# Two K tiles of the second z unit moved in between the small matmuls of the SSD stage

## What was changed

K tile 0 of unit `U_Z + 1` is issued after the products of B and C and ahead of the sums under the masks; K tile 1 between these sums and the decay sums of the running streams. The wait for ScalarE's emptying of the tail transposes now stands ahead of K tile 0. In the loop, unit `U_Z + 1` starts at K tile 2. The matmuls are the same, in number and in shape.

```diff
         last.then_inc(cb_done, 1)
 
 
+        pe.wait_ge(tail_done, 1)
+        unit(U_Z + 1, 0, hn_hi, hn_lo, lambda k: None, ks=(0,))
         pe.wait_ge(wd_ready, 1)
-        pe.wait_ge(tail_done, 1)
         nh = TT * HEADS
         np_ = ST * HEADS
         for q, mask in enumerate((upto, after)):
             mm(pC[:, q * nh:q * nh + np_], mask[:, 0, :], dt_a[:, 0:np_], start=True, stop=True)
             mm(pC[:, q * nh + np_:(q + 1) * nh], mask[:, 1, :], dt_a[:, np_:nh], start=True, stop=True)
         mm(pC[:, 2 * nh:3 * nh], ones[:, :], dt_a[:, :], start=True, stop=True)
+        unit(U_Z + 1, 0, hn_hi, hn_lo, lambda k: None, ks=(1,))
         for j in range(HP):
             last = mm(pC[:, 3 * nh + j * DEC_BATCH:3 * nh + (j + 1) * DEC_BATCH],
                       gd[:, :, :].rearrange("p a b -> p (a b)")[:, j * P:(j + 1) * P], stream_of[:, :],
@@ -1368,7 +1370,7 @@
                         seg(LAST_P)
                 elif k == YO_AT and s + 1 == LAST_P:
                     carried(LAST_P)
-            unit(U_Z + s + 1, 0, hn_hi, hn_lo, inner)
+            unit(U_Z + s + 1, 0, hn_hi, hn_lo, inner, ks=range(0 if s else 2, KD))
         seg(LAST_P + 1)
         within(LAST_P)
         step_state(LAST_P)
```

## The computation

```python
def hybrid_mixer(h, ...):
    proj = h @ w_in
    u, v, z, xbc, dt_raw = jnp.split(proj, [s1, s2, s3, s4], axis=-1)
    xbc_c, conv_new = causal_conv(xbc, conv0, conv_w, conv_b)
    xs, bm, cm = jnp.split(xbc_c, ...)
    dt = jax.nn.softplus(dt_raw + dt_bias)
    y, ssm_new = ssd_scan(xs, dt, -jnp.exp(a_log), bm, cm, ssm0)
    y = (y + d_skip[:, None] * xs).reshape(bsz, t_len, SSD_WIDTH) * jax.nn.silu(z)
    ...

def ssd_scan(x, dt, a, bm, cm, h0):
    a_cum = jnp.cumsum(dtr * a, axis=2)
    decay = jnp.exp(jnp.where(mask, seg, -jnp.inf))      # seg: differences of a_cum
    cb = jnp.einsum('bclgn,bcsgn->bcgls', cr, br)
    y_diag = jnp.einsum('bcgls,bcghls,bcsghp->bclghp', cb, decay, xdt)
    decay_states = jnp.exp(a_cum[:, :, -1:] - a_cum)
    states = jnp.einsum('bcsgn,bcsgh,bcsghp->bcghpn', br, decay_states, xdt)
    ...
```

## The kernel as it stood

| | |
|---|---|
| median of 3 runs | 1442.93 us (1442.92 to 1444.68) |
| profiled execution | 1445.51 us, span 1443.9 us |
| granted TensorE clock, mean of the span | 0.998 |
| TensorE busy | 1422.3 us, 99% |
| VectorE busy | 1014.5 us, 70% |
| ScalarE busy | 663.6 us, 46% |
| share of TensorE in the chain that ended last | 92% |

### Its profile

The page is one execution under the profiler, slowest core; times in us unless marked ns, Lnnn a source line. Parts: engine busy times, 40 slices in busy tenths (PEclk is TensorE's granted clock), DMA queues, the critical chain, the costliest instruction groups (busy, mean ns, idle before and its releaser), DMA issues.

```text
span 1443.9 us, 25671 instructions
## 1 busy us (share of the span) xinstructions
PE 1422.3 (99%) x10202; PEld 1372.2 (95%) x10202; DVE 1014.5 (70%) x1742; ACT 663.6 (46%) x1186; POOL 71.5 (5%) x121
## 2 busy tenths in 40 slices
PE   7999999999999999999999999999999999999998
PEld 6899999999999999999789999998999999999997
DVE  5767677676776776667886567557767676767776
ACT  5543525253435444666825453226425253444354
POOL 3100000000000130000100000004000000000001
PEclk9999999999999999999999999999999999999999
DMA  9752434444344612231362222444324233231222
GB/s 319 213 187 61 159 105 146 117 147 147 110 139 132 184 30 74 74 93 54 98 187 77 67 73 63 133 143 122 110 56 143 67 88 88 71 105 52 81 74 74
DMA packets 219564, 161.02 MB, mean 112 GB/s; under 512 B 6858, under 2 KB 204678, under 8 KB 219458
## 3 DMA queue, kind: packets, MB, share of 16 engines
q1 hardware_dynamic: 217490, 153.89, 35.7%
q0 software_dynamic: 1696, 5.56, 1.3%
q10 hardware_dynamic: 272, 0.10, 0.0%
HBM read 151.50 MB, written 8.03 MB: 110 GB/s over the span
## 4 chain that ended last, share of the span: by engine, by line
PE 92%; DVE 3%; DMA 2%; ACT 1%; POOL 1%; issue 1%; SPq 0%; DVEq 0%; ACTq 0%; POOLq 0%
PE acc L864 25%; PE acc L1196 19%; PE pC L1087 18%; PE acc L1087 14%; PE acc L1075 4%; PE pB L986 2%; PE acc L1145 2%; PE pC L1336 1%; DMA ada_raw<-in_w_ada 1%; DMA raw<-in_ffn_w 1%; PE pB L945 1%; PE pB L1321 1%; PE pC L1471 1%; PE pC L1355 1%; PE acc L881 0%
## 5 line engine op out<-in xcount | busy, mean ns | idle before, releaser
L1569 ACT ACTIVATE slot<-raw 128x512 fp32r<-128x512 f32 (+1 forms) x310 | 189.7, 616 | 239.4 <-PE acc L1196 137.8
L2142 DVE TENSOR_TENSOR slot<-raw,slot 128x512 fp32r<-128x512 f32 (+1 forms) x310 | 208.6, 677 | 53.8 <-ACT slot L1569 51.3
L1196 PE MATMUL acc<-hid_hi,slot 128*128 128x320 f32 x1240 | 238.5, 310 | 0.0
L1087 PE MATMUL pC<-hn_hi,slot 128*128 128x320 f32 x912 | 216.3, 309 | 0.0
L1196 PEld LDWEIGHTS acc<-hid_hi,slot 128*128 128x128 f32 x1240 | 195.1, 188 | 2.9 <-issue 2.1
L864 PE MATMUL acc<-hn_hi,whi 128*128 128x320 f32 x672 | 161.5, 322 | 0.0
L1087 PEld LDWEIGHTS pC<-hn_hi,slot 128*128 128x128 f32 x912 | 156.2, 188 | 2.5 <-issue 2.5
L864 PE MATMUL acc<-hn_hi,wlo 128*128 128x320 f32 x672 | 153.5, 310 | 0.0
L864 PE MATMUL acc<-hn_lo,whi 128*128 128x320 f32 x672 | 153.5, 310 | 0.0
L1087 PE MATMUL acc<-tT,slot 128*128 128x320 f32 x912 | 146.3, 309 | 0.0
L1196 PE MATMUL acc<-hid_lo,slot 128*128 128x320 f32 x620 | 142.0, 308 | 0.0
(11 more groups left out here) (389 smaller groups left out, 2404.3 us busy)
## 6 DMA issues: line engine op xcount, KB each, us to landing
raw<-in_ffn_w SPq DMA_DIRECT2D x86, 512.0 KB, 5.1
sraw<-in_w_ada SPq DMA_DIRECT2D x26, 1024.0 KB, 7.2
wraw<-in_w_in SPq DMA_DIRECT2D x36, 512.0 KB, 3.6
raw<-in_ffn_w SPq DMA_DIRECT2D x16, 1024.0 KB, 5.0
ada_raw<-in_w_ada SPq DMA_DIRECT2D x8, 1024.0 KB, 11.0
wraw<-in_w_out SPq DMA_DIRECT2D x16, 512.0 KB, 4.2
raw<-in_ffn_w SPq DMA_DIRECT2D x8, 768.0 KB, 4.4
sraw<-in_w_ada_final SPq DMA_DIRECT2D x6, 1024.0 KB, 7.5
```

The source lines that it names most:

```text
L1087: last = mm(out, w[:, kk * P:(kk + 1) * P], a, start=(first and kk == 0 and t == 0), stop=(kk == KQ - 1 and t == 2), skip_group_check=not ...
L1196: last = mm(a[h], w[t // 2][:, k, :], (hid_hi, hid_lo)[t % 2][:, k * TOK + h * HALF:k * TOK + (h + 1) * HALF], start=(k == 0 and t == 0), ...
L1569: A(slot_as(fi, b, 0), source_of(fi, b), ACT.Copy).then_inc(blk_hi, 1)
L2142: V.tensor_tensor(out=slot_as(fi, b, 1), in0=source_of(fi, b), in1=slot_as(fi, b, 0).bitcast(F32), op=ALU.subtract).then_inc(blk_lo, 1)
```

## Expected

TensorE was taken to bound the stretch; up to 1.6 us of clock gain would become a wait for gd, 1.76 us shift less 1.66 us slack = +0.1 us, so no change: 1443.0 us, range 1441.5 to 1444.5.

## Measured

About level: a run takes 0.18% more time than it did.

| | before | after |
|---|---|---|
| median of 18 runs each | 1443.47 us | 1446.36 us |
| lowest to highest | 1442.82 to 1444.89 us | 1444.50 to 1448.45 us |
| ratio, 95% interval | | 1.0018 (1.0011 to 1.0025) |
| profiled execution, span | 1445.51 us, 1443.9 us | 1444.61 us, 1443.0 us |
| TensorE busy | 1422.3 us | 1423.5 us |

The change makes the kernel slower by 2.9 us, 0.2%. The two profiled executions say the opposite, and the reason is that the times of each kernel stand in groups. Before: 10 of 18 runs at 1442.8 to 1443.7 us, 8 at 1444.3 to 1444.9. After: 5 at 1444.5 to 1444.9 us, 6 at 1446.2 to 1446.7, 7 at 1447.5 to 1448.5. The first trace of before is of a longer execution than any of the 18, the trace of after of one from the shortest group. Neither is typical.

What follows compares the result with a forecast made beforehand.

Steps and rivals of the forecast that it cites:

- the clock falls to 0.50 behind the small matmuls, and winning it back gives up to 1.6 us: TensorE, first K tiles of the second z unit and first seg: low clock costs 1.36 + 0.26 = 1.6 us, the most winnable.
- 1.76 us of shift less 1.66 us of old slack: Start of within: gd's delay from two K tiles, less its earlier lead over TensorE, leaves +0.1 us.
- `gd` is ready 1.66 us before `within` needs it: Before the change, VectorE finishes gd at 621.74 us, while TensorE comes to the first within at 623.4 us.
- the sums, and `gd` with them, come 1.76 us later, and TensorE idles some 1.7 us: Ahead of within: two K tiles of 0.88 us delay VectorE's chain, gd at 623.5 us; TensorE, there at 621.8, waits.
- a clock which falls all the same beside the new wait would add about 1.5 us, 1444.5 us: Slow side of the forecast, TensorE around within: low clock despite the moved K tiles; slower by over 0.2% given 0.05.

## Looking back

### Why the prediction was wrong

It forecast no change, 1443.0 us (1441.5 to 1444.5), on the ground that what the higher clock gives is taken by a wait for `gd`, the tile that VectorE makes and the matmuls of `within` read. The change made the kernel slower, 1446.36 against 1443.47 us. The wait was forecast rightly; what it was set off against was, in most executions, not there.

- **The main cause.** The two K tiles stand ahead of the sums from which, through ScalarE and VectorE, `gd` is made, and so `gd` comes later. In executions in which TensorE's clock holds through the small matmuls, TensorE then stands still for 1.51 us ahead of `within`, and the clock falls behind that wait: in the trace of a run of the changed kernel of 1447.52 us it is at 0.51 from 625.0 to 628.3 us. Wait (1.51 us), restart of `within` (0.24) and fall (1.64) make up the 3.4 us that this stretch takes longer than in a run of before of 1443.50 us with the clock full throughout. With both K tiles together ahead of the sums the trace has the same wait, 1.52 us, and a fall behind it. Of the 18 runs of the changed kernel 13 took 1446.2 us or more. With `within` moved behind two more K tiles, so that it did not wait, the kernel took 1444.80 us, ratio to before 1.0007 (0.9998 to 1.0017). With TensorE's order left as the change has it, and `gd` made so early that the wait was 0.69 us, the kernel took 1444.11 us, ratio to before 1.0003 (0.9993 to 1.0012): nearly the whole loss was gone.

- **The step that failed: the clock falls to 0.50 behind the small matmuls, and winning it back gives up to 1.6 us.** In the prediction's sum, 1.76 us of shift less 1.66 us of old slack, the second term rests on this fall. It was read from one trace, and the fall is not in every execution. A second trace of the kernel before, of a run of 1443.50 us, has full clock over the whole stage, and the four K tiles take 3.52 us in place of 4.88. (The first `seg` takes 1.02 us there, not the 0.93 us of the second `seg` that the prediction compared with, so a fall costs 1.53 us and not 1.62.) The times agree: 10 of 18 runs of before lie at 1442.8 to 1443.7 us, by the traces too short to have had the fall; 8 lie at 1444.3 to 1444.9, and some of these may be runs with a full clock and a late start (below). For most executions there was nothing to win back. The traced execution of 1445.51 us was longer than any of those 18, and the spread of the three times known before, 1442.92 to 1444.68 us, was already as wide as the effect. Nor do the two K tiles keep the clock up for certain: in the first trace of the changed kernel it fell at 618 us all the same.

- **That `gd` is ready 1.66 us before `within` needs it: wrong where the clock holds.** The slack was made by the low clock itself, which brought TensorE late to `within`. At full clock 0.12 us are left. With only K tile 0 moved and the clock full, a shift of only 0.88 us already made TensorE wait 0.64 us.

- **That the sums, and `gd` with them, come 1.76 us later, and TensorE idles some 1.7 us: right.** From the end of the products of B and C to the end of the sums, the kernel took 617.01 - 614.21 = 2.80 us before and 619.42 - 614.85 = 4.57 us after, 1.77 us more; from there to `gd` 4.25 and 4.24 us. The wait was 1.51 us. It is not set off by anything in the executions that had kept their clock, and the shortest run went from 1442.82 to 1444.50 us. Three of the five shortest runs of the changed kernel have a mean clock of 0.999, and every traced execution with a fall in this stretch has 0.998 or less; so these probably had the wait and no fall. None of them was traced.

- **That a clock which falls all the same beside the new wait would add about 1.5 us, 1444.5 us: right in mechanism, wrong in weight and base.** The fall behind the wait cost, against a `within` that also starts from a wait but at full clock (2.00 us), 2.47 - 2.00 = 0.47 us, then 1.81 - 0.91 = 0.90 us in the state step and 3.79 - 3.52 = 0.27 us in the K tiles, 1.64 us in all. But it comes on top of the wait, and the base is 1442.9 us. From the end of the products of B and C to the second `seg` the traces give 13.5 us (before, clock held), 15.0 us (before, clock fell: 629.73 - 614.69), 15.3 us (after, clock fell early, no long wait) and 16.9 us (after, wait and late fall). The change trades 13.5 or 15.0 us for 15.3 or 16.9.

- **The third group of times.** The stretch does not always start at the same time: in the nine traces TensorE begins the tail transposes at 608.3 to 609.9 us. The difference arises in the first 100 us, ahead of all that the change touches. In the two traces of the changed kernel, 609.62 and 608.32 us, a load of feed-forward weights is on the chain for 10.41 us in the one and not on the chain in the other. The run of 1447.52 us has the late start, together with the wait and the late fall; without it that run would be at 1446.2 us, where the middle group of after lies. No run of that middle group was traced, so this is worked out and not shown.

- **What stays open.** Making `gd` 1.2 us later without any reordering lifted the shortest run by 1.1 us, but no run of 10 is quite long enough for a fall of the clock behind the wait (the longest took 1445.57 us). With the reordering and a wait of 0.69 us, one run in 10 was above 1446 us. So the late fall came with the long waits (1.51 and 1.52 us, one trace each) and not with the short ones (0.64 and 0.69 us, one trace each); whether it also needs the order of the change, or only a wait of 1.5 in place of about 1.1 us, was not separated. Whether the K tiles between the small matmuls make the early fall rarer is open, too: with the order of the change and the shorter wait, none of the 10 runs lies between 1444.4 and 1446.2 us, where 5 of the 13 runs of before in that comparison lie, but the one trace there can't tell why. Nor is it known what decides whether the clock falls around `seg` or holds: the same program did both. The Trainium skill says in "TensorE: Matmul & The Clock Gate", section "What's actually happening", that what watches the engine's activity runs freely and does not start anew with a kernel. The traces agree as far as they go: in one execution of the unchanged kernel the clock fell at 618 us, and in another it did not fall in this stretch at all.

### What to carry to other kernels

Slack that is read from a trace holds for the clock of that trace: where an engine was slow just ahead of a wait, work the slack out again for the full clock before something is moved into it. Filling a run of small matmuls with dense work is only free if nothing later waits for the results of the small ones; here letting the exponentials of the sums go sooner brought the time back to that of before, and no run put the K tiles behind the sums. And when a few runs differ by as much as the effect that is looked for, one trace is one execution: take a trace from each group of times before a cost is called the rule.

### What the runs showed of the hardware

TensorE's clock fell while the engine was busy without a break: in the first traces of both kernels there is no idle time ahead of the fall at 618 us (busy 12.10 of 12.10 us from 606 to 618.1 us before, 11.90 of 11.90 us from 606 to 617.9 us after), only some 8 us of small matmuls before the change, and small matmuls with two K tiles among them after it. Mixing in dense work did not rule the fall out, and in other executions the same 8 us passed without one. Each fall in this stage lasted some 3.4 us and cost 1.5 to 1.6 us. A `within` that starts from a wait at full clock took 2.00 us, one that follows other matmuls without a break 1.76 us counted from their end, so each such stop costs 0.24 us beyond its idle time.
